# Hybrid DeltaNet / block-sparse attention layer on eight cores: full-size weights for every product of the shared rounds, output weights loaded during the rounds

**Profiler page.** The page is one execution under the profiler, slowest core; times in us unless marked ns, Lnnn a source line. Parts: engine busy times, 40 slices in busy tenths (PEclk is TensorE's granted clock), DMA queues, the critical chain, the costliest instruction groups (busy, mean ns, idle before and its releaser), DMA issues. The chain is left out here.

```text
span 1613.5 us, 30386 instructions; the slowest of 8 cores (1585.0 to 1613.5 us)
## 1 busy us (share of the span) xinstructions
PE 1266.1 (78%) x10508; PEld 802.1 (50%) x10508; DVE 920.9 (57%) x1509; ACT 788.5 (49%) x1502; POOL 795.6 (49%) x757
## 2 busy tenths in 40 slices
PE   2877887988845898899999999948980588889891
PEld 1334444544434665565656566524660465656561
DVE  1854867777756666677666676625861143443532
ACT  1543444444434676677767777732320244444431
POOL 4734555555542544455444544515755035564645
PEclk8998999999977999999999999968975699989986
DMA  9914123311025555535555333233218947878740
GB/s 145 175 28 91 50 64 73 69 36 41 27 79 81 113 117 120 106 93 119 119 125 131 74 80 80 61 74 120 85 40 262 331 180 296 299 263 304 286 183 26
DMA packets 69713, 203.50 MB, mean 126 GB/s; under 512 B 8112, under 2 KB 33968, under 8 KB 63168
## 3 DMA queue, kind: packets, MB, share of 16 engines
q0 software_dynamic: 19568, 129.33, 31.7%
q1 hardware_dynamic: 50000, 72.23, 14.7%
HBM read 215.25 MB, written 69.43 MB: 176 GB/s over the span
## 5 line engine op out<-in xcount | busy, mean ns | idle before, releaser
L392 DVE SCALAR_TENSOR_TENSOR acc<-raw,cw,acc 128x512 f32<-128x512 f32 (+1 forms) x288 | 258.0, 899 | 138.6 <-ACT acc L344 106.4
L936 ACT ACTIVATE PT<-bank 128x512 bf16<-128x512 f32 x288 | 172.0, 597 | 99.4 <-PE bank L815 84.7
L268 PE MATMUL bank<-xT,wsl 128*128 128x512 bf16 (+1 forms) x768 | 172.1, 373 | 30.1 <-DMA wsl<-w_sl 19.9
L1329 PE MATMUL bank<-exT,W 128*128 128x256 bf16 x1408 | 172.2, 279 | 0.0
L1329 PEld LDWEIGHTS bank<-exT,W 128*128 128x128 bf16 x1408 | 140.1, 100 | 32.6 <-issue 6.8
L1541 DVE TENSOR_TENSOR t<-bank,sg 128x512 f32<-128x512 f32 x44 | 30.0, 681 | 214.9 <-PE bank L1329 210.2
L994 DVE CAST Bk<-bank 128x512 bf16<-128x512 f32 x128 | 88.2, 689 | 95.2 <-PE bank L721 95.1
L268 PEld LDWEIGHTS bank<-xT,wsl 128*128 128x128 bf16 x768 | 76.8, 103 | 105.1 <-issue 55.1
L1341 PE MATMUL bank<-W,he 128*128 128x512 bf16 x352 | 95.2, 419 | 41.5 <-DVE he L1545 41.5
L810 PE MATMUL bank<-qT,kT 128*128 128x256 bf16 x576 | 113.2, 278 | 16.5 <-ACT PT L936 15.7
L827 PE MATMUL bank<-V,PT 128*128 128x129 bf16 x1152 | 117.3, 225 | 4.2 <-issue 3.1
(11 more groups left out here) (261 smaller groups left out, 2818.6 us busy)
## 6 DMA issues: line engine op xcount, KB each, us to landing
s_we<-w_e POOLq DMA_DIRECT2D x16, 1536.0 KB, 13.8
s_hx<-c_pad SPq DMA_DIRECT2D x11, 1032.0 KB, 8.4
hin<-s_hx SPq DMA_DIRECT2D x11, 1032.0 KB, 16.3
xT<-xT POOLq DMA_DIRECT2D x8, 1024.0 KB, 10.9
GR<-s_gr SPq DMA_DIRECT2D x32, 256.0 KB, 5.5
xt<-x_own SPq DMA_DIRECT2D x16, 512.0 KB, 3.6
wsl<-w_sl POOLq DMA_DIRECT2D x20, 256.0 KB, 40.1
s_kn<-qc SPq DMA_DIRECT2D x32, 128.0 KB, 3.2
```

What stands on the lines that cost most here:

```text
L268: ins = pe.matmul(bk[:, 0:n], lhsT=wsl[slice_of(u)][:, c, :], rhs=x[:, c, t0:t0 + n], start=(c == 0), stop=(c == 7))
L392: ins = dve.scalar_tensor_tensor(out=acc[m][:, 0:w], in0=raw[m][:, k:k + w], scalar=cw[:, comp_of(u), k:k + 1], in1=acc[m][:, 0:w], op0=AL ...
L936: act.activation(out=PT[u % 3][:], in_=S[:], func=AF.Exp, scale=SCALE)._wait_ge(t_sc, u + 1).then_inc(t_ex, 1)
L1329: ins = pe.matmul(bk[:, jc * 256:(jc + 1) * 256], lhsT=W[k % NW][:, w0:w0 + 128], rhs=xT[k // NX % 2][:, c, :], start=(c == 0), stop=(c == 7))
```

**Old kernel.**

| quantity | value |
|---|---|
| time, median of 3 runs (lowest, highest) | 1613.29 us (1612.0, 1618.17) |
| profiled execution: its time, its span | 1615.42 us, 1613.5 us (core 2) |
| spans of the eight cores | 1585.0 to 1613.5 us |
| granted TensorE clock, mean of the span, by core | 0.898 to 0.912 |
| core 2, 700 to 740 us, in the rounds: TensorE, VectorE, ScalarE, GpSimd busy | 37.67, 26.57, 29.24, 18.73 of 40 us |
| core 2, 980 to 1020 us, in the rounds: the same | 37.75, 28.47, 29.06, 18.39 of 40 us |
| granted clock in these two stretches | 1.00, 1.00 |
| DMA share of the rounds, in stretches of 40 us | 0.21 to 0.65 |
| output product in the tail (L1261), 256 matmuls | 61.2 us busy, 20.5 us idle before them, released by the load of `wout` |
| four 128x128 products in the rounds, from start to the start of the next (L721 at 1015.99, L737 at 1016.21) | 0.22 us |

**Task.**

```python
# gated DeltaNet, 4 heads, chunks of 64 tokens (q, k normalised; g a cumulated log decay)
lhs  = tril(k_beta @ k.T * decay, -1) + I
w_c  = solve(lhs, k_beta * exp(g)) ; u_c = solve(lhs, v_beta)
def step(state, (qk, q_dec, w, u, k_dec, g_last)):
    v_new = u - w @ state
    o     = q_dec @ state + qk @ v_new
    state = state * g_last + k_dec.T @ v_new
# block-sparse attention (MoBA), 4 heads: rope; each query attends causally to its own
# block of 256 keys and to the 3 earlier blocks with the largest q . mean(k)
# then
mix = concat(y_dn, y_mb) @ w_out
h   = layer_norm(alpha * x + mix)
out = layer_norm(alpha * h + moe(h))      # top-1 of 4 groups, top-2 of 4 SwiGLU experts in it
```

**Change tried.**

- `biasT` gets 128 rows, the upper 64 of them zero; the bias product multiplies 128 rows by 128 columns.
- `WT` and `QD` become [128, heads, 4, 64] with two zero quarters per head: chunk 0 is (values, zeros), chunk 1 is (zeros, values). `vn` gets one buffer for each chunk, zero in the other chunk's rows. All scan products then take 128 rows and 128 columns, and add zeros into the rows of the other chunk.
- Since the product with `WT` now writes all rows of the bank, the values product (`TT` by `VB`) is made a second time, in round 4.
- `QD` and `WT` have one buffer in place of two, `EG` two in place of one; GpSimd's product for `QD` moves from round 2 to round 7.
- `attn_out` (the transposes of a finished group and their copy) comes after the scan in TensorE's and ScalarE's order.
- The output weights are loaded in eight parts by GpSimd's DMA queue in round 6 of tiles 17, 19, ... 31: four into the first half of each head's queries in `qT`, which the units of the first four query blocks alone read, four into a new tile `wlo`, which earlier held the gates of the selection. The load in the tail is gone; the rounds' stage ends only when all eight have landed.

```diff
-    biasT = sb('biasT', [64, TOWN], BF16)
+    biasT = sb('biasT', [128, TOWN], BF16)
-    TT, WT, KD, VB, QT, QD = (f2(n, [128, 512], BF16) for n in ('TT', 'WT', 'KD', 'VB', 'QT', 'QD'))
+    TT, KD, VB, QT = (f2(n, [128, 512], BF16) for n in ('TT', 'KD', 'VB', 'QT'))
+
+    WT, QD = (sb(n, [128, NH, 4, 64], BF16) for n in ('WT', 'QD'))
...
+    FIRST_HALF = 1 + max(u for u, (h, j, n) in enumerate(units) if j < 4)
...
+    def chunk(a, h, c):
+        return a[:, h, 2 * c:2 * c + 2, :].rearrange("p a k -> p (a k)")
...
+            def values(sl):
+                for h in range(NH):
+                    pe.matmul(SV[:, hs(h)], lhsT=TT[sl][:, hs(h)], rhs=VB[sl][:, hs(h)], start=(h == 0), stop=False)
...
+                    if c:
+                        values(sl)
                     for h in range(NH):
-                        ins = pe.matmul(SV[c * 64:(c + 1) * 64, hs(h)], lhsT=WT[sl][:, h * 128 + c * 64:h * 128 + (c + 1) * 64], rhs=Sbf[:, hs(h)], start=False, stop=(h == 3))
+                        ins = pe.matmul(SV[:, hs(h)], lhsT=chunk(WT, h, c), rhs=Sbf[:, hs(h)], start=False, stop=(h == 3))
...
-                            pe.matmul(SO[rows, hs(h)], lhsT=QD[sl][:, h * 128 + c * 64:h * 128 + (c + 1) * 64], rhs=Sbf[:, hs(h)], start=(h == 0), stop=False)
+                            pe.matmul(SO[:, hs(h)], lhsT=chunk(QD, h, c), rhs=Sbf[:, hs(h)], start=(c == 0 and h == 0), stop=False)
...
-                        ins = pe.matmul(SP[:, hs(h)], lhsT=KD[sl][rows, hs(h)], rhs=vn[sl][rows, hs(h)], start=True, stop=True)
+                        ins = pe.matmul(SP[:, hs(h)], lhsT=KD[sl][:, hs(h)], rhs=vn[c][:, hs(h)], start=True, stop=True)
...
-                            ins = pe.matmul(SO[rows, hs(h)], lhsT=QT[sl][rows, h * 128 + c * 64:h * 128 + (c + 1) * 64], rhs=vn[sl][rows, hs(h)], start=False, stop=(h == 3))
+                            ins = pe.matmul(SO[:, hs(h)], lhsT=QT[sl][:, hs(h)], rhs=vn[c][:, hs(h)], start=False, stop=(c == 1 and h == 3))
...
-                    ins = pe.matmul(S[:].rearrange("p (a q) -> p a q", a=2), lhsT=C.ident_bf[0:64, h * 16 + n:h * 16 + n + 1].to_broadcast([64, 128]), rhs=biasT[:, qs].unsqueeze(1).to_broadcast([64, 2, 256]),
+                    ins = pe.matmul(S[:].rearrange("p (a q) -> p a q", a=2), lhsT=C.ident_bf[:, h * 16 + n:h * 16 + n + 1].to_broadcast([128, 128]), rhs=biasT[:, qs].unsqueeze(1).to_broadcast([128, 2, 256]),
...
-                if i - 2 in ends:
-                    attn_out(ends.index(i - 2))
                 if r == 1 and t > 1 and owned(t - 2):
                     scan_out(t - 2)
                 if t:
                     scan(t - 1, r)
+                if i - 2 in ends:
+                    attn_out(ends.index(i - 2))
...
-                elif r == 2 and owned(t):
-                    b, ts_ = t // 2, slice((t % 2) * 128, (t % 2 + 1) * 128)
-                    pool.wait_ge(lq[(b // 2) % 2], 32 * (b // 4 + 1))
-                    pool.tensor_tensor(out=heads(QD[t % 2][:]), in0=heads(EG[:]), in1=qn[(b // 2) % 2][:, :, ts_], op=ALU.mult)._wait_ge(e_eg, o + 1).then_inc(g_qd, 1)
...
+                elif r == 6 and t > 16:
+                    c = (t - 17) // 2
+                    pool.dma_start(out=(qT if c < 4 else C.wlo)[:, c % 4, 0:D], in_=C.d_wout[:, c, :])._wait_ge(t_sc, FIRST_HALF).then_inc(k_wo, 16)
+                elif r == 7:
+                    if t + 1 < NTL:
+                        decay_beta(t + 1)
+                    if owned(t):
+                        b, ts_ = t // 2, slice((t % 2) * 128, (t % 2 + 1) * 128)
+                        pool.wait_ge(lq[(b // 2) % 2], 32 * (b // 4 + 1))
+                        if o:
+                            pool.wait_ge(s_o, 2 * o)
+                        pool.tensor_tensor(out=QD[:, :, 0:4:3, :], in0=EG[o % 2][:].rearrange("p (h a k) -> p h a k", h=NH, a=2),
+                                           in1=qn[(b // 2) % 2][:, :, ts_].rearrange("p h (a k) -> p h a k", a=2), op=ALU.mult)._wait_ge(e_eg, o + 1).then_inc(g_qd, 1)
...
+            sp.wait_ge(k_wo, 16 * 8)
...
-            pe.wait_ge(o_w, 16)
...
-            pool.dma_start(out=wout[:], in_=C.d_wout, max_dma_last_dim=8192).then_inc(o_w, 16)
```

More of the change, by code:

```diff
@@ L601, in stage_mix @@
     kmb = sb('kmb', [128, NH, NBLK], BF16)
-    gate = sb('gate', [128, NH, NT_OWN, NBLK], F32)
-    gmax = sb('gmax', [128, NH, NT_OWN, 8], F32)
-    gbias = sb('gbias', [128, NT_OWN, NH, NBLK], BF16)
-    biasT = sb('biasT', [64, TOWN], BF16)
+    gate = C.wlo[:, 0:2, :].bitcast(F32).rearrange("p a (h t n) -> p (a h) t n", t=NT_OWN, n=NBLK)
+    gmax = C.wlo[:, 2, :].bitcast(F32).rearrange("p (h t n) -> p h t n", h=NH, n=8)
+    gbias = C.wlo[:, 3, :].rearrange("p (t h n) -> p t h n", h=NH, n=NBLK)
+    biasT = sb('biasT', [128, TOWN], BF16)
     betar, beta2, ln_r = (sb(n, [128, NTL, NH], F32) for n in ('betar', 'beta2', 'ln_r'))
@@ L615, in stage_mix @@
     w512 = lambda name, dt: sb(name, [128, 512], dt)
-    Dm, Db, DQ, A0, B0, QK, EG = (w512(n, dt) for n, dt in (
-        ('Dm', F32), ('Db', F32), ('DQ', F32), ('A0', BF16), ('B0', BF16), ('QK', BF16), ('EG', BF16)))
+    Dm, Db, DQ, A0, B0, QK = (w512(n, dt) for n, dt in (
+        ('Dm', F32), ('Db', F32), ('DQ', F32), ('A0', BF16), ('B0', BF16), ('QK', BF16)))
+    EG = f2('EG', [128, 512], BF16)
     Ak, Bk, Yk = f2('Ak', [128, 512], BF16), f2('Bk', [128, 512], BF16), f2('Yk', [128, 512], BF16)
     XW = w512('XW', BF16)
-    TT, WT, KD, VB, QT, QD = (f2(n, [128, 512], BF16) for n in ('TT', 'WT', 'KD', 'VB', 'QT', 'QD'))
+    TT, KD, VB, QT = (f2(n, [128, 512], BF16) for n in ('TT', 'KD', 'VB', 'QT'))
+    WT, QD = (sb(n, [128, NH, 4, 64], BF16) for n in ('WT', 'QD'))
     vn = f2('vn', [128, 512], BF16)
@@ L626, in stage_mix @@
     rec = sb('rec', [128, 2], F32)
-    atk = sb('atk', [128, 256], BF16)
+    atk = masks[:, 3, :].bitcast(BF16)
     M1 = masks[:, 0, :]
@@ L631, in stage_mix @@
     k_const, k_mask, k_nmask, k_caus = sem('k_const'), sem('k_mask'), sem('k_nmask'), sem('k_caus')
+    k_wo = sem('k_wo')
     k_we, k_pad, k_gr, c_gr, c_gc = sem('k_we'), sem('k_pad'), sem('k_gr'), sem('c_gr'), sem('c_gc')
@@ L760, in scan @@
                         pe.wait_ge(n_vn, 2 * t)
-                    for h in range(NH):
-                        pe.matmul(SV[:, hs(h)], lhsT=TT[sl][:, hs(h)], rhs=VB[sl][:, hs(h)], start=(h == 0), stop=False)
+                    values(sl)
                     pe.wait_ge(e_wt, t + 1)
@@ L769, in scan @@
                     else:
-                        pe.wait_ge(c_s0, 2)
+                        pe.wait_ge(c_s0, 7)
+                    if c:
+                        values(sl)
                     for h in range(NH):
-                        ins = pe.matmul(SV[c * 64:(c + 1) * 64, hs(h)], lhsT=WT[sl][:, h * 128 + c * 64:h * 128 + (c + 1) * 64], rhs=Sbf[:, hs(h)], start=False, stop=(h == 3))
+                        ins = pe.matmul(SV[:, hs(h)], lhsT=chunk(WT, h, c), rhs=Sbf[:, hs(h)], start=False, stop=(h == 3))
                     ins.then_inc(s_ws, 1)
@@ L776, in scan @@
                     m = 2 * t + c
-                    rows = slice(c * 64, (c + 1) * 64)
                     if own:
@@ L887, in grown @@
                 o = local(t)
-                if o:
-                    act.wait_ge(g_qd, o)
-                act.activation(out=EG[:], in_=GR[t % 2][:], func=AF.Exp)._wait_ge(lg[t % 2], 16 * (t // 2 + 1)).then_inc(e_eg, 1)
+                if o > 1:
+                    act.wait_ge(g_qd, o - 1)
+                act.activation(out=EG[o % 2][:], in_=GR[t % 2][:], func=AF.Exp)._wait_ge(lg[t % 2], 16 * (t // 2 + 1)).then_inc(e_eg, 1)
             def prep(t, r):
@@ L901, in prep @@
                 elif r == 7:
-                    act.activation(out=WT[sl][:], in_=H0[:], func=AF.Copy, scale=-1.0)._wait_ge(p_wt, t + 1).then_inc(e_wt, 1)
+                    act.activation(out=WT[:, :, 0:4:3, :], in_=H0[:].rearrange("p (h a k) -> p h a k", h=NH, a=2), func=AF.Copy, scale=-1.0)._wait_ge(p_wt, t + 1).then_inc(e_wt, 1)
                 if r == 3 and t + 1 < NTL and owned(t + 1):
@@ L912, in scan @@
                     rows = slice(c * 64, (c + 1) * 64)
-                    act.activation(out=vn[sl][rows, :], in_=SV[rows, :], func=AF.Copy)._wait_ge(s_ws, 2 * t + c + 1).then_inc(n_vn, 1)
+                    act.activation(out=vn[c][rows, :], in_=SV[rows, :], func=AF.Copy)._wait_ge(s_ws, 2 * t + c + 1).then_inc(n_vn, 1)
                 if r == 7 and owned(t):
@@ L956, in _ @@
             act.wait_ge(c_bt, 1)
-            act.activation(out=biasT[:, 0:1024], in_=S_bf[0:64, 0:1024], func=AF.Copy)
-            act.activation(out=biasT[:, 1024:2048], in_=AO_bf[0:64, 0:1024], func=AF.Copy).then_inc(c_bT, 1)
+            act.activation(out=biasT[0:64, 0:1024], in_=S_bf[0:64, 0:1024], func=AF.Copy)
+            act.activation(out=biasT[0:64, 1024:2048], in_=AO_bf[0:64, 0:1024], func=AF.Copy).then_inc(c_bT, 1)
             act.wait_ge(c_nw, 1)
+            act.wait_ge(c_s0, 7)
```

(26 more changed lines are left out.)

**After the run.** New time over old: 0.9732, so faster.

| quantity | before | after |
|---|---|---|
| time, median | 1615.66 us (4 runs) | 1571.53 us (4 runs) |
| ratio after / before | | 0.9732 (95% interval 0.9705 to 0.9758) |
| profiled execution: time, span | 1615.42, 1613.5 us | 1572.95, 1571.4 us |
| spans of the cores | 1585.0 to 1613.5 us | 1547.7 to 1571.4 us |
| granted clock, mean of the span, by core | 0.898 to 0.912 | 0.905 to 0.913 |

The medians take in every execution, also those in which one die ran at a lower granted clock (1601.15 us after the change), and the ratios leave these out, so kernels are compared by their ratios.

The account below looks back on a forecast made before the run. The prediction took TensorE to bound the rounds, with VectorE's handovers limiting the gain. From 1613 us it took 33 for full-size products, 3 for the moved transposes and 14 for the load: 1563 us, 1545 to 1588 in 8 of 10 cases.

Parts of the forecast that it names:

- bias term: Rounds: about 240 biased units with the 64-row bias product, 0.2 us each, give 48 us less work for TensorE.
- scan term: Scan in the rounds: 192 narrow groups at 0.1 us save TensorE 19 us; 32 repeated values products take 7 us back.
- share that reaches the end: Rounds: 55% of TensorE's 60 us saving, 33 us, shortens the kernel, since VectorE passes every squaring on.
- In the rounds TensorE is the bound: Rounds: TensorE, busy 37.67 of 40 us with products back to back, sets the time.
- moved transposes: Rounds: making a finished attention group's transposes after the scan may give 3 us.
- load of the output weights: Start of the tail: the load holds it for 17.24 us; landing during the rounds instead saves 14 us.
- rival of a slower kernel: Rounds: repeated products and GpSimd's QD product lengthen each of 32 tiles by 0.7 us, about 1622 us; slower 0.02.

**Why the forecast was right in direction and near in size.**

**The main cause.** The kernel takes 1571.53 us in place of 1615.66. In the mean of the cores 28 of these us come from the rounds, where every product of TensorE is now full-size, and 13 from loading the output weights ahead of the tail. The cause in the rounds: a product whose weights use half the rows or half the columns of the array costs TensorE about 0.1 us at each change between that size and the full one. In the rounds before, the steps from start to start (medians of each core) were 0.31 us from the scores to the 64-row bias and 0.32 from the bias on; with the same products at 128 rows they are 0.22 and 0.21. The weight loads show it. Before (core 2; PEld is the weight load):

```profile
1050.35 0.38 PE L810 MATMUL bank<-qT,kT 128*128 128x256 bf16 x2
1050.66 0.09 PEld L815 LDWEIGHTS bank<-biasT,ident_bf 64*128 64x128 bf16 x1 [0.21 <-issue]
1050.66 0.39 PE L815 MATMUL bank<-biasT,ident_bf 64*128 64x512 bf16 x1
1050.98 0.23 PEld L827 LDWEIGHTS bank<-V,PT 128*128 128x128 bf16 x4 [0.23 <-issue]
1050.98 0.41 PE L827 MATMUL bank<-V,PT 128*128 128x129 bf16 x4
```

After (core 0):

```profile
961.41 0.10 PEld L828 LDWEIGHTS bank<-biasT,ident_bf 128*128 128x128 bf16 x1
961.52 0.43 PEld L840 LDWEIGHTS bank<-V,PT 128*128 128x128 bf16 x4
```

Before, the load of the 64-row weights and the one behind it each left the load path idle for 0.21 and 0.23 us and started only with their own product: nothing was loaded under the running product. After the change, the load for the bias starts 0.11 us ahead of its product (961.52) and the next one 0.22 us ahead of its own (961.74). It is the change that costs, not the narrow size: the load of the 64-row weights takes 0.09 us against 0.10 for 128 rows, and inside a group of four narrow products (`WT`, `QD`, `KD` or `QT`) the starts are 0.056 us apart on core 2 before, as inside a group of four full ones. The Trainium skill, TensorEngine Tiling (Array Packing), Key Properties, says that "Changing tiling mode (not just tile) drains the TensorE". If each size of weights counts as a mode, that rule makes every change of size cost once, on the way in and on the way out, and the trace agrees: 0.09 to 0.12 us each. That the time follows was shown by undoing it: with the bias product alone back on 64 rows the rounds took 550.4 us in place of 537.4, and with the bias product alone on 128 rows in the old kernel 543.5 in place of 565.5.

**The bias term was right.** I had counted 48 us less for TensorE, 240 biased units at 0.10 + 0.10 us; the steps measured are 0.31 + 0.32 before and 0.22 + 0.21 after, 0.20 us less for each of 240.

**The scan term was too small: this is a mis-sized step.** I had counted 19 us less for TensorE from the padded products of the scan, and 7 us more for the values product that is made twice, 12 net. I priced a narrow group of four at its own length, 0.32 against 0.22 us, and left out what the full-size product ahead of it pays. That one takes 0.31 to 0.32 us to the start of a narrow one and 0.22 to a full one. On core 2 before the change, read from all steps of the rounds, the two `WT` groups of a tile cost 0.2 us each more than full-size ones; the `KD` groups 0.2 us each where they stand alone (16 tiles), and 0.43 us with `QD` and `QT` around them (16 tiles: 0.09 us into `QD`, 0.12 from `QD` to `KD`, 0.10 from `KD` to `QT` and 0.12 out of `QT`, since the three are of three different sizes). That is 32 x 0.4 + 32 x 0.2 + 32 x 0.43 = 33 us, less 7 us for the repeated values product: 26 in place of 12. The run with everything but the bias product padded bears it out: it took 15 us off the rounds, which is more than the 12 us that I had given TensorE's whole saving there.

**The share that reaches the end was too large, and the reason given was half of it.** I had let 55% of TensorE's saving reach the end, because VectorE passes on every squaring. With the corrected scan term TensorE has 74 us less to do. The rounds got 28 us shorter (31 on the four cores that have hardly any of the stalls told of at the end): 38 to 42%. The rest turned into waits. TensorE's waits on core 1 from 505 to 1000 us, before (engine, line, for what: us, times, longest; L834 is the transposes of a finished attention group, L810 the scores, L715 the squaring, L698 the transposes of `A0`, L827 the product with `V`):

```profile
PE bank L834 <- DVE atk L1026: 17.1, 26, 2.1
PE bank L810 <- ACT PT L936: 14.3, 28, 1.0
PE bank L715 <- DVE Bk L994: 3.7, 13, 0.8
PE bank L698 <- DVE A L984: 2.8, 8, 0.5
PE bank L827 <- ACT yT L940: 0.5, 2, 0.3
```

and after (the same products at L847, L823, L724, L707 and L840; `masks` is the trace's name for the buffer `atk` there):

```profile
PE bank L823 <- ACT PT L950: 23.8, 56, 1.0
PE bank L847 <- DVE masks L1041: 18.0, 19, 2.2
PE bank L724 <- DVE Bk L1009: 13.1, 23, 1.0
PE bank L707 <- DVE A L999: 6.9, 11, 0.7
PE bank L840 <- ACT yT L954: 6.5, 15, 0.8
PE bank L752 <- DVE Yk L1016: 1.5, 6, 0.4
```

For VectorE it waits 23.6 us before and 39.5 after, for ScalarE 14.8 and 30.3: 16 us more for each. I had named VectorE alone. ScalarE makes the exponential that frees the score bank, in order behind its copies for the squaring, the scan and the squares of the output, and TensorE's 28 waits for it became 56. Such waits are counted from the modelled end of the product before, so of a gap between starts up to 0.17 us is not in them. Read from start to start over the whole rounds, the account closes. On the four cores with hardly any stalls (1, 3, 5, 7) the shortest step of each kind of product, times its count, sums to about 466 us before and 396 after, 70 less; what the steps take beyond that grows from about 97 to 135 us, 38 more; the difference is the 31 us.

**"In the rounds TensorE is the bound" was too simple.** With one VectorE operation per chunk cut to a column (38 us less for VectorE, a tenth of its work there) the old kernel's rounds fell by 12 us, the new one's by 16, so VectorE's handovers lay on the path before the change too. The change still brings 32 us with that operation cut, so this operation takes only 4 us of the missing gain. How much more would come with the rest of VectorE's work, or with ScalarE relieved, was not tried: that both take a share is read from the waits alone.

**The moved transposes gave nothing.** I had counted 3 us for making the transposes of a finished attention group after the scan. With them back ahead of the scan the kernel took 1570.0 us, a ratio of 0.973 to the kernel before, the same as with the move, and its rounds 532.7 us against 537.4.

**The load of the output weights was right.** I had counted 14 us for loading them during the rounds. The gap between the rounds and the tail fell from 20.6 to 3.5 us, and the output and router stretch grew from 111.1 to 115.0 us, since the first rows of x are now awaited: 13 us net. With the load alone put back in the tail, as eight loads, the gap was 23.6 us, 3 us longer than before the change since eight are issued in place of one. That kernel took 1595.99 us, 21 us more than the full change by the ratios; 14 of the 18 us that it adds in the mean of the cores lie at these marks, the other 4 are scatter or unexplained.

**The sum.** Forecast: 36 us from the rounds and 14 from the load, 1563 us, range 1545 to 1588. Measured: 28 and 13, and 1571.53 us. A scan term 14 us too small stood against a share too large and a move that was worth nothing, and 8 us were left. That they had opposite signs was luck: 55% of the 74 us and the 3 us of the move would have taken 44 us off the rounds, where 28 came. **The rival of a slower kernel**, that the repeated products and the GpSimd product between two decay steps lengthen every tile by 0.7 us (1621 us by its own terms, 1613 + 22 - 14), is refuted: the rounds shortened on all eight cores, and between 505 and 1000 us no wait of TensorE for GpSimd appears after the change on any core.

**What to carry to other kernels.**

In a packed stream of products, look for those with other rows or columns than their neighbours and read their cost from start to start, including the start of the product ahead; here zeros up to the full size were cheaper than two changes of size. Before counting such a saving, list TensorE's waits for the other engines: where three engines pass a result round in every step, as here, 38 to 42% of what TensorE saved reached the end, and a second saving was worth less than the first (the scan's products brought 15 us alone and 6 on top of the bias product). A load that the next stage waits for can go under the stage before it, if some buffer there has been read for the last time. Expect the next load in line to take a few us of its place, here 4 us for that of x.

**What the hardware showed beyond that.**

A change of size costs the same 0.09 to 0.12 us for half rows (`KD`, 64x128), half columns (`WT`, 128x64) and both (`QT`, 64x64), and also between two different narrow sizes: in the old kernel `QD` (128x64) to `KD` (64x128) was 0.34 us, `KD` to `QT` (64x64) 0.32.

TensorE has one-off stalls that no wait explains, in kernels of both kinds; this one on core 2 after the change, between two matmuls of one group:

```profile
591.27 0.34 PE L840 MATMUL bank<-V,PT 128*128 128x129 bf16 x3
597.12 0.29 PE L840 MATMUL bank<-V,PT 128*128 128x129 bf16 x1 [5.51 <-issue]
597.35 0.58 PE L724 MATMUL bank<-Ak,Bk 128*128 128x128 bf16 x4
```

The products of four behind it take 0.58 us and more in place of 0.39: the granted clock was 0.78 in the stretch from 590 to 600 us, which holds both levels, 2.4 GHz and 1.2 GHz. The engine was idle for 5.5 us, and the products behind that were at the lower level. In the profile after the change four cores have 8 to 12 us of such stalls and rounds of 538.5 to 548.6 us, the other four under 3 us and rounds of 531.2 to 531.8; before it three of the same four had 5 to 10 us. What causes the stall stays open.
